# Projection weights in four full slabs, the second layer's first norm inside the down product, and a rearranged beginning

## The diff under test

The slabs of `w_pr` and `w_pa` for the same 256 output columns go into one slab, in two loads on one semaphore; the ring's numbering counts the extra load. The output product's second split is ordered ahead of the last merge piece. In the first layer's second down product the pieces of the next layer's first norm are run among the slabs. At the beginning TensorE waits for the first gains alone, the other gains are transposed within the second slab, the first slab comes and is split in two halves, ScalarE copies the last input piece out, and there are fewer warming matmuls.

```diff
-WO = PROJ + 2 * DP
+WO = PROJ + DP
 def slot(layer, n):
     v = layer * SLABS + n
-    return v % 4, v // 4
+    pairs = [k * SLABS + PROJ + i for k in range(DEPTH) for i in range(DP)]
+    return v % 4, v // 4 + sum(p <= v and p % 4 == v % 4 for p in pairs)
 # SyncE
-                        load(layer, 0, first + s, up[f][s], (0, KC), 0)
+                        if layer == 0 and f == 0 and s == 0:
+                            for half, landed in enumerate((first_half, raw_loaded[0])):
+                                dst = raw[:, 0, half * 4 * CW:(half + 1) * 4 * CW].rearrange("p (k f) -> p k f", k=4)
+                                sp.dma_start(dst, up[0][0][0:1, :, 4 * half:4 * half + 4, 0:CW].rearrange("l p k f -> p (l k) f"))\
+                                    .then_inc(landed.sem, 16)
...
-                def proj_slab(n):
-                    load(layer, 0, PROJ + n, (w_pr_v, w_pa_v)[n % 2], (0, 4), n // 2 * CW)
+                def proj_slab(i):
+                    sp.wait_ge(slab_used.sem, slab_used.after(layer, PROJ + i - 3))
+                    at = slot(layer, PROJ + i)[0]
+                    for half, src in enumerate((w_pr_v, w_pa_v)):
+                        dst = raw[:, at, half * 4 * CW:(half + 1) * 4 * CW].rearrange("p (k f) -> p k f", k=4)
+                        sp.dma_start(dst, src[ds(layer, 1), :, 0:4, ds(i * CW, CW)].rearrange("l p k f -> p (l k) f"))\
+                            .then_inc(raw_loaded[at].sem, 16)
 # ScalarE
-                hi_slab(UP1)
-                act.wait_ge(gains_done.sem, 1)
-                for i in range(DP - 1):
-                    rms(0, i, G_FFN1)
-                    rms_square(0, i)
-                rms(0, DP - 1, G_FFN1)
-                hi_slab(UP1 + 1)
-                rms_square(0, DP - 1)
+                if layer == 0:
+                    act.wait_ge(gains_done.sem, 1)
+                    rms(0, 0, G_FFN1)
+                    act.wait_ge(first_half.sem, 16)
+                    act.activation(w_hi[:, 0, 0:4 * CW], raw[:, 0, 0:4 * CW], ACT.Copy).then_inc(first_hi.sem, 1)
+                    act.wait_ge(first_tr.sem, DP + 1)
+                    act.activation(xT[:, KC - 2:KC, :], ps[:, KC - 2:KC, 0:T], ACT.Copy).then_inc(x_last.sem, 1)
+                    rms(0, 1, G_FFN1)
+                    act.wait_ge(raw_loaded[0].sem, 16)
+                    act.activation(w_hi[:, 0, 4 * CW:], raw[:, 0, 4 * CW:], ACT.Copy).then_inc(hi_done.sem, 1)
+                    rms(0, 2, G_FFN1)
...
+                    hi_slab(UP1 + 1)
+                    for i in range(DP):
+                        rms_square(0, i)
...
-                hi_slab(PROJ, 4)
-                hi_slab(PROJ + 1, 4)
+                hi_slab(PROJ)
                 act.wait_ge(z_done.sem, z_done.after(layer, evicted(Z_SLABS)))
...
                 for i in range(1, DP):
-                    hi_slab(PROJ + 2 * i, 4)
-                    hi_slab(PROJ + 2 * i + 1, 4)
+                    hi_slab(PROJ + i)
                     if i > 1:
                         merge_hi(i - 2)
                 hi_slab(WO)
                 merge_hi(DP - 2)
+                hi_slab(WO + 1)
                 merge_hi(DP - 1)
-                hi_slab(WO + 1)
...
-                ffn(1, 2, UP2, DOWN2, None)
+                ffn(1, 2, UP2, DOWN2, (lambda i: rms(3, i, G_FFN1, layer + 1)) if layer + 1 < DEPTH else None)
 # TensorE
-            keep_awake(6, 22)
+            keep_awake(6, 14)
             pe.wait_ge(x_loaded.sem, 16 * 3)
-            pe.wait_ge(gains_loaded.sem, 16 * 9)
-            pe.transpose(ps[:, 7, T:T + DEPTH * GL], gain_rows[:, :], ident[0:DEPTH * GL, 0:DEPTH * GL]).then_inc(first_tr.sem, 1)
+            pe.wait_ge(first_gain.sem, 16)
+            pe.transpose(ps[:, 7, T:T + DEPTH * KC], gain_rows[0:DEPTH * KC, :], ident[0:DEPTH * KC, 0:DEPTH * KC]).then_inc(first_tr.sem, 1)
...
-            keep_awake(1, 14)
-            pe.wait_ge(x_done.sem, x_done.after(0, 0))
+            keep_awake(1, 6)
...
-                    slab(0, PROJ + 2 * i, bank, or_hi, or_lo, 0, 4)
+                    proj_half(i, 0, bank, or_hi, or_lo)
                     pe.wait_ge(oa_lo_done.sem, oa_lo_done.after(layer, 1))
-                    slab(0, PROJ + 2 * i + 1, bank + 2, oa_hi, oa_lo, 0, 4)
+                    proj_half(i, 1, bank + 2, oa_hi, oa_lo)
 # VectorE
-                lo_slab(UP1)
-                for i in range(DP - 1):
-                    rms(0, i, G_FFN1)
-                    rms_add(0, i)
...
+                if layer == 0:
+                    rms(0, 0, G_FFN1)
+                    dve.wait_ge(first_hi.sem, 1)
+                    dve.tensor_tensor(w_lo[:, 0, 0:4 * CW], raw[:, 0, 0:4 * CW], w_hi[:, 0, 0:4 * CW].bitcast(F32), ALU.subtract)\
+                       .then_inc(first_split.sem, 1)
+                    x_copy(2)
+                    rms(0, 1, G_FFN1)
+                    dve.wait_ge(hi_done.sem, 1)
+                    dve.tensor_tensor(w_lo[:, 0, 4 * CW:], raw[:, 0, 4 * CW:], w_hi[:, 0, 4 * CW:].bitcast(F32), ALU.subtract)\
+                       .then_inc(split_done.sem, 1)
...
                 for i in range(1, DP):
-                    lo_slab(PROJ + 2 * i, 4)
-                    merge(i - 1)
-                    lo_slab(PROJ + 2 * i + 1, 4)
-                    merge_sum(i - 1)
+                    lo_slab(PROJ + i)
                     if i > 1:
                         merge_lo(i - 2)
+                    merge(i - 1)
+                    merge_sum(i - 1)
```

More of the change, by code:

```diff
@@ L320, in trunk @@
         mg_done = signal("mg_done", DP)
-        LINKS = 35
-        dve_link = signal("dve_link", LINKS)
+        dve_link = signal("dve_link")
         pool_passed = signal("pool_passed")
@@ L326, in trunk @@
         warm_set = signal("warm_set")
+        first_gain, first_half = signal("first_gain", 1, 0, 16), signal("first_half", 1, 0, 16)
+        first_hi, first_split, x_last, gains_tr = (signal(n) for n in ("first_hi", "first_split", "x_last", "gains_tr"))
         first_tr, gains_done, zeroed = signal("first_tr"), signal("gains_done"), signal("zeroed")
@@ L360, in up_slabs @@
                     for s in range(2):
-                        load(layer, 0, first + s, up[f][s], (0, KC), 0)
-                    sp.wait_ge(gains_loaded.sem, 16 * 9)
+                        if layer == 0 and f == 0 and s == 0:
[3 more added lines that the diff above has]
+                                    .then_inc(landed.sem, 16)
+                        else:
+                            load(layer, 0, first + s, up[f][s], (0, KC), 0)
+                    sp.wait_ge(gains_loaded.sem, 16 * 8)
                     with sp.Fori(0, UP_PAIRS // 2) as t:
@@ L412, in _ @@
                 z_slab(21)
-                for n in range(2 * DP):
-                    proj_slab(n)
+                for i in range(DP):
+                    proj_slab(i)
                 for i in range(DP):
@@ L434, in _ @@
             pool.wait_ge(pages_loaded.sem, 16)
-            pool.wait_ge(gains_loaded.sem, 16 * 9)
+            pool.wait_ge(gains_loaded.sem, 16 * 8)
             for layer in range(DEPTH):
@@ L481, in _ @@
             for (row, n), arr in zip(G_PARTS, (g_ffn1, g_mix, g_ffn2, gn_gain, gn_bias)):
-                act.dma_start(gain_rows[DEPTH * row:DEPTH * (row + n), :], arr.rearrange("l (c p) -> (l c) p", p=P)).then_inc(gains_loaded.sem, 16)
+                act.dma_start(gain_rows[DEPTH * row:DEPTH * (row + n), :], arr.rearrange("l (c p) -> (l c) p", p=P))\
+                    .then_inc((gains_loaded if row else first_gain).sem, 16)
             for (row, n), arr in zip(G_PARTS[5:], (g_q, g_k)):
@@ L503, in hi_slab, with rms @@
                     hi(0, n, chunks)
-                def rms(r, i, g0):
+                def rms(r, i, g0, of=layer):
                     act.wait_ge(x_done.sem, x_done.after(layer, DP * r - DP + i + 1))
                     for c in (2 * i, 2 * i + 1):
-                        last = act.activation(h_hi[:, c, :], xT[:, c, :], ACT.Copy, scale=gain(layer, g0 + c))
+                        last = act.activation(h_hi[:, c, :], xT[:, c, :], ACT.Copy, scale=gain(of, g0 + c))
                     last.then_inc(h_hi_done.sem, 1)
@@ L539, in ffn @@
                             hi(t, first_up + 2 * b + 4)
+                    if layer == 0 and f == 0:
+                        act.wait_ge(gains_done.sem, 2)
                     up_silu(f, UP_PAIRS - 1, 0)
@@ L560, in _ @@
                 eps_col = EPS
-                hi_slab(UP1)
-                act.wait_ge(gains_done.sem, 1)
-                for i in range(DP - 1):
-                    rms(0, i, G_FFN1)
-                    rms_square(0, i)
-                rms(0, DP - 1, G_FFN1)
-                hi_slab(UP1 + 1)
-                rms_square(0, DP - 1)
+                if layer == 0:
[9 more added lines that the diff above has]
+                    rms(0, 2, G_FFN1)
+                    act.wait_ge(x_last.sem, 1)
+                    for c in (KC - 2, KC - 1):
```

(67 more changed lines are left out.)

## What the kernel has to compute

```python
x = x + 0.5 * swiglu(rmsnorm(x, g_ffn1), w1_ffn1, w3_ffn1, w2_ffn1)   # d_ff 2816
z = rmsnorm(x, g_mix) @ w_in                                         # 1024 -> 5632
oa, o_r = attention(z), groupnorm(retention(z)) * silu(gr)           # 288 x 512 each
merged = sigmoid(gate_a) * (oa @ w_pa) + sigmoid(gate_r) * (o_r @ w_pr)
x = x + merged @ w_o
x = x + 0.5 * swiglu(rmsnorm(x, g_ffn2), w1_ffn2, w3_ffn2, w2_ffn2)
```

## The kernel as it stood

| | |
|---|---|
| median of 3 runs | 1515.66 us (1511.58 to 1519.48) |
| profiled execution | 1512.67 us, span 1511.0 us |
| TensorE matmul busy | 1488.8 us (99%) x11981, granted clock 0.998 |
| VectorE, ScalarE busy | 834.6 us (55%), 663.2 us (44%) |
| one split of a slab, mean | 1.81 us on ScalarE (L500), 2.17 us on VectorE (L1285) |
| first layer, before the gates' sigmoids (L725, L726) | table load 497.47 to 498.76 us, sigmoids to 500.98 us |
| second weight slab's first matmul | 26.05 us |

### Profiler output for the unedited kernel

How to read it: one execution, slowest core, us unless ns; L and a number is a source line. 1 busy time by engine, 2 the same in 40 slices (tenths; PEclk the granted TensorE clock), 3 DMA queues, 4 the chain that set the end, 5 groups by cost and what they waited for, 6 DMA issues and landing times.

```text
span 1511.0 us, 28947 instructions
## 1 busy us (share of the span) xinstructions
PE 1488.8 (99%) x11981; PEld 1406.1 (93%) x11981; DVE 834.6 (55%) x946; ACT 663.2 (44%) x695; POOL 143.7 (10%) x269
## 2 busy tenths in 40 slices
PE   8999999999999999999999999999999999999998
PEld 7999999998768999999999999999987789999998
DVE  5555545455437665554465554555563566655543
ACT  5444335434326454443264443463342554544432
POOL 1000000242322000000000000003323300000000
PEclk9999999999999999999999999999999999999999
DMA  8555555686887545554545545547769836555452
GB/s 286 163 160 164 164 158 167 212 278 212 279 258 238 182 145 164 165 167 154 179 147 163 165 160 172 170 158 224 260 224 305 286 109 201 158 161 161 157 174 87
DMA packets 240914, 284.71 MB, mean 188 GB/s; under 512 B 8080, under 2 KB 223440, under 8 KB 240688
## 3 DMA queue, kind: packets, MB, share of 16 engines
q1 hardware_dynamic: 219120, 212.48, 44.0%
q0 software_dynamic: 21216, 69.49, 13.9%
q10 hardware_dynamic: 480, 1.36, 0.2%
HBM read 275.04 MB, written 8.26 MB: 187 GB/s over the span
## 4 chain that ended last, share of the span: by engine, by line
PE 89%; ACT 4%; DVE 3%; DMA 2%; issue 1%; ACTq 0%; POOLq 0%; POOL 0%
PE ps L763 26%; PE ps L765 25%; PE ps L764 25%; PE ps L921 3%; PE ps L1004 2%; PE ps L931 2%; ACT w_hi L500 2%; DVE w_lo L1285 2%; PE ps L906 1%; DMA out<-attn_s 1%; PE ps L1070 1%; DMA kv<-in_cache_k 0%; PE ps L911 0%; DMA attn_s<-in_state_ret 0%; DMA gain_rows<-in_g_k 0%
## 5 line engine op out<-in xcount | busy, mean ns | idle before, releaser
L763 PE MATMUL ps<-h_hi,w_hi 128*128 128x288 f32 x2112 | 638.0, 302 | 4.0 <-DVE w_lo L1285 2.5
L764 PE MATMUL ps<-h_hi,w_lo 128*128 128x288 f32 x2112 | 623.6, 295 | 0.0
L765 PE MATMUL ps<-h_lo,w_hi 128*128 128x288 f32 x2112 | 621.8, 294 | 0.0
L1285 DVE TENSOR_TENSOR w_lo<-raw,w_hi 128x2048 fp32r<-128x2048 f32 (+2 forms) x204 | 441.8, 2166 | 275.4 <-ACT w_hi L500 275.4
L500 ACT ACTIVATE w_hi<-raw 128x2048 fp32r<-128x2048 f32 (+2 forms) x204 | 370.0, 1814 | 379.9 <-PE ps L765 376.0
L763 PEld LDWEIGHTS ps<-h_hi,w_hi 128*128 128x128 f32 x2112 | 396.7, 188 | 25.9 <-issue 20.3
L764 PEld LDWEIGHTS ps<-h_hi,w_lo 128*128 128x128 f32 x2112 | 397.5, 188 | 0.6
L765 PEld LDWEIGHTS ps<-h_lo,w_hi 128*128 128x128 f32 x2112 | 398.0, 188 | 0.0
L765 PE MATMUL ps<-arena,w_hi 128*128 128x288 f32 x704 | 208.8, 297 | 0.0
L763 PE MATMUL ps<-arena,w_hi 128*128 128x288 f32 x704 | 208.5, 296 | 0.0
L764 PE MATMUL ps<-arena,w_lo 128*128 128x288 f32 x704 | 205.7, 292 | 0.0
(11 more groups left out here) (208 smaller groups left out, 1329.8 us busy)
## 6 DMA issues: line engine op xcount, KB each, us to landing
raw<-in_w_ffn SPq DMA_DIRECT2D x104, 1024.0 KB, 5.3
raw<-in_w_in SPq DMA_DIRECT2D x44, 1024.0 KB, 6.5
kv<-in_cache_k POOLq DMA_DIRECT2D x128, 256.0 KB, 3.6
kv<-in_cache_v POOLq DMA_DIRECT2D x128, 256.0 KB, 4.3
raw<-in_w_ffn SPq DMA_DIRECT2D x32, 896.0 KB, 4.6
raw<-in_w_o SPq DMA_DIRECT2D x8, 1024.0 KB, 5.4
attn_s<-in_state_ret SPq DMA_DIRECT2D x8, 512.0 KB, 7.9
out<-attn_s SPq DMA_DIRECT2D x8, 512.0 KB, 4.1
```

The source lines that it names most:

```text
L763: pe.matmul(out, w, x, start=start, stop=False)
L764: pe.matmul(out, wl, x, start=False, stop=False)
L765: return pe.matmul(out, w, xl, start=False, stop=stop)
L1285: dve.tensor_tensor(w_lo[:, at, 0:n], raw[:, at, 0:n], w_hi[:, k % 2, 0:n].bitcast(F32), ALU.subtract)\
```

## Forecast, written ahead of the run

The prediction took TensorE, busy 1488.8 of 1511.0 us, to set the end; savings of 3.7, 2 and 3.4 us summed to 9 us off 1515.66 us, about 1506.5 us, with 1501 to 1512.5 us eight times in ten.

## Timing with the edit

About level: a run takes 0.43% less time than it did.

| | before | changed |
|---|---|---|
| median of 20 executions | 1511.69 us (1509.66 to 1519.48) | 1507.46 us (1497.72 to 1515.49) |
| ratio | | 0.9957 (0.9942 to 0.9973) |
| profiled execution, its span | 1512.67 us, 1511.0 us | 1497.72 us, 1496.0 us |

The ratio is a gain of 6.5 us (4.1 to 8.8 us); the two medians, taken for themselves, differ by 4.2 us. The profiled execution of the changed kernel is its fastest, 9.7 us under its median; that is the question of what follows.

What follows compares the result with a forecast made beforehand.

Steps and rivals of the forecast that it cites:

- The beginning: Kernel start: earlier transposes and half-slab splits bring the second slab from 26.0 to near 22.3 us, 3.7 us saved.
- The boundary between the two layers: Layer boundary: with the norm among the down slabs, waits of 1.3 and 0.8 us both go, 2 us saved.
- The projections: Both layers' projections: full slabs give splitting engines twice the time; net 1.7 us a layer, 3.4 us in both.
- The wait for the second projection slab's split: In the projections: behind the table load and sigmoids, this wait becomes 0.8 to 2.1 us instead of about 0.7.
- the three places: Beginning, layer boundary and projections, priced at 3.7, 2 and 3.4 us, together 9 us.
- the frame of the sum: Whole span: every layer matmul stays, so only TensorE's idle time, 22 us in all, can be given back.
- The clock: At the beginning: less warming could hold 1.2 GHz through two slabs, 12.8 us more, about 1519 us; slower by over 0.5%: 0.05.

Runs made afterwards that it cites:

- the second session: The changed kernel run again without edit beside the kernel before: 1505.51 us against 1514.19 us, ratio 0.9952 (0.9931 to 0.9973).

## Looking back

### Why the prediction was right in direction and place, and too large in size

The forecast was 1506.5 us, 1501 to 1512.5 us, from 9 us off 1515.66 us, and the measured median is 1507.46 us, ratio 0.9957 (0.9942 to 0.9973), that is 6.5 us. That the times agree within 1 us is luck: the base, the median of three executions, was 4.0 us above the median of twenty, 1511.69 us, and from that one the same 9 us would have given 1502.7 us. A gain of 0.43% also fell where the forecast saw the smaller chance, within 0.5% (0.35, against 0.60 for more).

**The main cause of the gain** is what was forecast: TensorE is busy 99% of the span, and the change starts it earlier and takes away waits that end on a split or on a norm piece. With the retention state's loads cut to an eighth in both kernels, so that TensorE never waits for them, the spans are 1506.2 and 1495.2 us: 11.0 us, of which the places counted in the traces explain 10.6 us; the medians of these two kernels, 1509.31 and 1496.71 us, differ by 12.6 us. The fastest plain executions say the same, side by side: 1509.66 and 1497.72 us in one session, 1509.82 and 1497.79 us in another, 12 us apart in both. Why the medians show less of it stays open, below.

**The beginning**, forecast 3.7 us with the second slab at 22.3 us: it starts at 22.36 us instead of 26.05 us. The size is right, with misses on the way that made up for one another. The transposes did start near 8.8 us, at 8.69 us, but TensorE was held by the first gain block and not by the input rows: that block was issued 3.8 us before the last gain row of the kernel before (some 3 us were forecast) and took 6.68 us to land, where that row took 5.32 us. And a table load of ScalarE, 1.28 us, came onto the chain, which the forecast did not have; the first chunks started at 15.50 us, near 15 us as forecast.

**The boundary between the two layers**, forecast 2 us by letting TensorE's waits there of 1.3 us (a split) and 0.8 us (the last norm pieces) go: no wait is left there. Right.

**The projections**, forecast 1.7 us a layer: 2.5 and 2.3 us. The two waits that should go, 1.5 us at the output product's first slab and 1.1 us for a split, went. The wait for the second projection slab's split, which comes behind a table load and two sigmoids now, was given as 0.8 to 2.1 us and was 0.8 us, since ScalarE's table load (486.51 to 487.79 us) ran ahead of the wait for the sigmoids' data (490.35 us), in time that was idle. This term was mis-sized, towards too little: the three places gave 10.6 us where 9 were forecast. With the projections' change alone the kernel took 1511.02 us, ratio 0.9975 (0.9954 to 0.9997).

**The step that failed** is the frame of the sum, that the change "can only give back idle time of TensorE, 22 us in all", read from one execution and subtracted from a median. The idle time differs between executions of one program, by TensorE's waits on the loads of the retention state. In one profile of the changed kernel it waited 5.4 us in three places: twice for the load of a layer's first head, 11.92 and 14.74 us from issue to landing, and once for a load that could only be issued when a store of the same buffer had landed, 7.03 and 7.19 us. Behind this last one it ran some 6.9 us at 1.2 GHz, and the span was 1506.3 us. In another profile of the same program there was no such wait, and the span was 1496.0 us. On one chip the kernel before took 1518.13 us with full loads (1513.60 to 1521.31) and 1509.31 us with the loads cut to an eighth (1507.87 to 1511.19): these waits, with 0.2 us on the caches in its profile, and the clock behind them cost its median execution 8.8 us. For the changed kernel the figure is less sure, some 9 to 11 us, as its full loads were timed on other occasions (1505.51 and 1507.46 us, against 1496.71 us with the small loads). No term of the forecast had them: the one such wait in the profile before, 1.4 us, was among its waits and was passed over. Both kernels have them, so they make the base and the median uncertain; that the changed kernel loses more by them, and gains less for it, is not shown.

**The clock**, named as the strongest way to slower since 14 and 6 warming matmuls took the place of 22 and 14: the granted clock did fall, but not at the beginning. In every trace it stood at full for the first 390 us. In the five traces with state waits it fell in the retention stage, at or within some 2 us behind waits of 1.4 to 2.6 us, but not at each, and every trace has it under 1.00 in the last 10 us. By the Trainium skill, "TensorE: Matmul & The Clock Gate", Part 1 ("The HAM clock gate"), TensorE's clock is gated between 1.2 and 2.4 GHz by how busy it has lately been; the traces agree with the two levels, as 17 matmuls in 5 us at a granted 0.50 against 37 at 1.00 show.

**What stays open.** The plain kernels differ by 6.5 us (4.1 to 8.8) and 7.3 us (4.1 to 10.4) in two sessions, without state waits by 11.0 to 12.6 us. The upper ends do not quite meet the lower figure, so either some 4 us are given back because the changed kernel meets more of these waits, or chance and chip play their part: the kernel before had medians of 1511.69, 1514.19 and 1518.13 us on its three occasions. In the second session the executions' mean clocks average 0.997 for either kernel, so a lower clock of the changed kernel is not what gives the time back there. The half of the change with the beginning and the boundary came out at ratio 0.9991 on one chip and 0.9946 on another; its 5.8 us lie inside the second interval (0.9927 to 0.9965) and outside the first (0.9968 to 1.0013). Plain and small loads of both kernels were not run side by side on one chip in enough executions to tell.

### What to carry to other kernels

When a change is worth less than one per cent, look in the profile for waits on transfers of which one took much longer than its like (14.74 us for a state load, where the faster profile has none above 11.3 us), and for a store and a load in turn: here these waits came to 5.4 us in one execution and to nothing in another, and a lower clock behind them added to it. Compare two profiles only after setting these lines aside, or take the wait away in both kernels, which here narrowed the spread of the kernel before from 7.7 to 3.3 us on one chip and let an 11 us effect be seen. And take the base from as many executions as the result will have: three of them put it 4 us too high here.

Fewer and fuller pieces, with a new order of the splits, took 2.5 and 2.3 us of waits away where the engines that split may only begin one piece ahead; which of the two did it was not tried.

### What the runs showed of the hardware

In a kernel whose TensorE is busy 99% of its span, a wait of 2.2 us was followed by a granted clock of 0.50, for some 6.9 us in one profile of the changed kernel, and a wait of 1.4 us by some 3.4 us of it in the profile of the kernel before (0.75 from 435 to 440 us). The length of the wait alone does not decide it: behind a 2.6 us wait in the second layer of that same profile of the changed kernel the clock stayed at 1.00. Part of the work there is matmuls with 32 output partitions; whether that matters was not tried.

A table load of ScalarE ran ahead of the wait of its activation in one place and behind one in another. Before the changed kernel's sigmoids it ran at 486.51 us, and the sigmoid at 490.35 us, when its data had come. Before the kernel's first activation it started at 10.93 us, only behind VectorE's copy of the first input piece, and the activation followed at 12.23 us.

The same 512 KB load of a head's state took from 4.5 to 14.7 us from issue to landing within one execution (the changed kernel's second profile).
